# A hybrid encoder step on one core: memory rows normed inside the last fox pair, forget gates in two products per block

### What is the reference?

```python
h = rms(x)
u, c_gate, b_gate, q, k, v, f_logit, q_mem = split(h @ w_in)
logf = log_sigmoid(f_logit + b_f)              # 8 columns, one for each fox head
cum = cumsum(concat(past_logf, logf))          # along the rows
y_fox = softmax(q @ k / 8 + cum_q - cum_k, causal) @ v      # 8 heads x 64
kv = rms(mem, g_mem) @ w_mem_kv                # 256 memory rows
y_mem = softmax(q_mem @ mem_k / 8) @ mem_v     # 4 heads x 64
x = x + concat(y_conv, y_fox, y_mem) @ w_out
```

### What does the change do?

- Forget gates: the high and the low part of the gate weights (8 columns each) stand side by side in one stationary tile, columns 0 to 7 and 64 to 71. TensorE makes two products per block instead of three; VectorE copies rows 64 to 71 of the bank out and adds them to rows 0 to 7 with the bias. The low weight now meets the low activation as well.
- The copy of the past log row goes ahead of the step that makes `f_e`, and the semaphore counts move with it.
- Forget rows are turned behind the third projection of the first fox pair (`n == 2`), not behind the second.
- The squares of the memory rows are made ahead of the last of three copies of row maxima in the last fox pair, into the exponentials' tile; their mean stands behind the fourteenth row maximum on VectorE, the estimate of the root on ScalarE behind exponential 14 (counted from 0), and the scaling on VectorE ahead of the first quotient of that pair.
- The memory rows are turned behind the first product of the memory pair instead of the second, second half first.

```diff
         wfr = sb("wf_raw", [P, KT, FH], F32, cs)
-        wfh = sb("wf_hi", [P, KT, P], F32R, cs)
-        wfl = sb("wf_lo", [P, KT, P], F32R, cs)
+        wfx = sb("wf_hi_and_lo", [P, KT, P], F32R, cs)
...
-            pool.memset(wfh[:, :, :].bitcast(F32), 0.0).then_inc(fg["wsplit"], 1)
-            pool.memset(wfl[:, :, :].bitcast(F32), 0.0).then_inc(fg["wsplit"], 1)
+            pool.memset(wfx[:, :, :].bitcast(F32), 0.0).then_inc(fg["wsplit"], 1)
...
             pool.memset(cin[:, 0:2], 0.0).then_inc(fg["wsplit"], 1)
+            pool.wait_ge(fg["wsplit"], 3)
+            pool.wait_ge(fg["wloaded"], 32)
+            pool.tensor_copy(wfx[:, :, 0:FH], wfr[:, :, :]).then_inc(fg["wsplit"], 1)
             pool.wait_ge(fg["wsplit"], 4)
-            pool.wait_ge(fg["wloaded"], 32)
-            pool.tensor_copy(wfh[:, :, 0:FH], wfr[:, :, :]).then_inc(fg["wsplit"], 1)
-            pool.wait_ge(fg["wsplit"], 5)
-            pool.tensor_tensor(wfl[:, :, 0:FH], wfr[:, :, :], wfh[:, :, 0:FH].bitcast(F32), ALU.subtract)\
+            pool.tensor_tensor(wfx[:, :, HD:HD + FH], wfr[:, :, :], wfx[:, :, 0:FH].bitcast(F32), ALU.subtract)\
...
             split_second(1, 2)
-            for h in range(2):
-                pool.wait_ge(mp["hi"], h + 1)
+            for h in (1, 0):
+                pool.wait_ge(mp["hi"], 2 - h)
...
             def last_mix_hi():
...
                 act.activation(hh[:, KT - 1, :], mixf[:, :], ACT.Copy).then_inc(MIX["hi_last"], 1)
+            def memory_squares(b0):
+                act.wait_ge(mp["loaded"], 32)
+                act.wait_ge(A["pv"], b0)
+                for t in range(2):
+                    if t:
+                        act.wait_ge(mp["act"], t)
+                    act.activation(PRT[:, 0:2, :].rearrange("p a n -> p (a n)"), memtok[t], ACT.Square,
+                                   accum_out=tiny[:, t:t + 1]).then_inc(mp["act"], 1)
             def attend(g):
...
                 for x in range(3):
+                    if (g, x) == (NG - 1, 2):
+                        memory_squares(b0)
...
                     exps(n)
+                    if (g, n) == (NG - 1, 14):
+                        act.wait_ge(mp["dve"], 1)
+                        rough(mp["act"], 2, tiny[:, 2:4], tiny[:, 14:16])
...
-            def memory_rough():
-                act.wait_ge(mp["loaded"], 32)
-                for t in range(2):
-                    if t:
-                        act.wait_ge(mp["act"], t)
-                    act.activation(vT[:, 0:D], memtok[t], ACT.Square, accum_out=tiny[:, t:t + 1]).then_inc(mp["act"], 1)
-                act.wait_ge(mp["dve"], 1)
-                rough(mp["act"], 2, tiny[:, 2:4], tiny[:, 14:16])
-            def memory_hi():
-                for h in range(2):
-                    act.wait_ge(mp["dve"], 5 + h)
-                    act.activation(memh[:, 4 * h:4 * h + 4, :], memf[h], ACT.Copy).then_inc(mp["hi"], 1)
+            def memory_hi(h):
+                act.wait_ge(mp["dve"], 6 - h)
+                act.activation(memh[:, 4 * h:4 * h + 4, :], memf[h], ACT.Copy).then_inc(mp["hi"], 1)
             def mem_squares(p, m):
...
             def mem_pairs():
-                memory_rough()
...
                 mem_rough(0, 0)
+                memory_hi(1)
                 mem_squares(0, 1)
-                memory_hi()
+                memory_hi(0)
...
                 dve.wait_ge(fg["proj"], c + 1)
-                dve.tensor_scalar(fz[:, s:s + w], bank(5 + c, w, FH), bfor[:, 0:1], None, ALU.add).then_inc(fg["dve"], 1)
+                b = 512 * (5 + c)
+                dve.tensor_copy(fe[:, s:s + w], PS[HD:HD + FH, b:b + w]).then_inc(fg["low"], 1)
+                dve.wait_ge(fg["low"], c + 1)
+                dve.scalar_tensor_tensor(fz[:, s:s + w], PS[0:FH, b:b + w], bfor[:, 0:1], fe[:, s:s + w], ALU.add, ALU.add)\
+                   .then_inc(fg["dve"], 1)
+            dve.wait_ge(fg["past"], 1)
+            dve.tensor_copy(FL[:, SEQ:SEQ + PAST], bank(1, PAST, FH)).then_inc(fg["dve"], 1)
...
             dve.scalar_tensor_tensor(fe[:, :], fz[:, :], -1.0, fz[:, :], ALU.mult, ALU.max).then_inc(fg["dve"], 1)
-            dve.wait_ge(fg["past"], 1)
-            dve.tensor_copy(FL[:, SEQ:SEQ + PAST], bank(1, PAST, FH)).then_inc(fg["dve"], 1)
             def memory_gain():
-                for k in range(KT):
-                    dve.wait_ge(mp["turned"], k // 2 + 1)
+                for k in (4, 5, 6, 7, 0, 1, 2, 3):
+                    dve.wait_ge(mp["turned"], (k + 4) % KT // 2 + 1)
+                    if k == 0:
+                        dve.wait_ge(MIX["stored"], 16 * MEMV)
...
                 dve.tensor_tensor(hl[:, b, :], src, hh[:, b, :].bitcast(F32), ALU.subtract).then_inc(MIX["lo"], 1)
+            def memory_mean():
+                dve.wait_ge(mp["act"], 2)
+                dve.tensor_scalar(tiny[:, 2:4], tiny[:, 0:2], 1.0 / D, None, ALU.mult).then_inc(mp["dve"], 1)
+            def memory_scaled():
+                dve.wait_ge(mp["act"], 4)
+                rstd(mp["dve"], 1, tiny[:, 2:4], tiny[:, 14:16], tiny[:, 12:14])
+                for t in range(2):
+                    dve.tensor_scalar(memtok[t], memtok[t], tiny[:, 12 + t:13 + t], None, ALU.mult)\
+                       .then_inc(mp["scaled"], 1)
             def attend(g):
...
                     smax(n)
+                    if (g, n) == (NG - 1, 13):
+                        memory_mean()
+                if g == NG - 1:
+                    memory_scaled()
...
                     mixed(x)
-            def memory_scaled():
-                dve.wait_ge(mp["act"], 2)
-                dve.tensor_scalar(tiny[:, 2:4], tiny[:, 0:2], 1.0 / D, None, ALU.mult).then_inc(mp["dve"], 1)
-                dve.wait_ge(mp["act"], 4)
-                rstd(mp["dve"], 1, tiny[:, 2:4], tiny[:, 14:16], tiny[:, 12:14])
-                for t in range(2):
-                    dve.tensor_scalar(memtok[t], memtok[t], tiny[:, 12 + t:13 + t], None, ALU.mult)\
-                       .then_inc(mp["scaled"], 1)
             def mem_normed(p, m):
...
             def mem_pairs():
-                memory_scaled()
+                memory_gain()
                 mem_normed(0, 0)
-                dve.wait_ge(MIX["stored"], 16 * MEMV)
-                memory_gain()
...
             def forget_gates():
-                pe.wait_ge(fg["wsplit"], 6)
+                pe.wait_ge(fg["wsplit"], 5)
...
                     for k in range(KT):
-                        mm = split3(pe, bank(5 + c, w), wfh[:, k, :], wfl[:, k, :], hh[:, k, s:s + w],
-                                    hl[:, k, s:s + w], k == 0, k == KT - 1)
+                        pe.matmul(bank(5 + c, w), wfx[:, k, :], hh[:, k, s:s + w], start=k == 0, stop=False)
+                        mm = pe.matmul(bank(5 + c, w), wfx[:, k, :], hl[:, k, s:s + w], start=False, stop=k == KT - 1)
...
             def turn_memory():
                 pe.wait_ge(mp["scaled"], 2)
-                for k in range(KT):
+                for k in (4, 5, 6, 7, 0, 1, 2, 3):
...
                         if n == 1:
-                            pe.wait_ge(fg["dve"], 5)
+                            pe.wait_ge(fg["dve"], 4)
...
                         turn_past()
-                    if g == 0 and n == 1:
+                    if g == 0 and n == 2:
...
                 mm.then_inc(A["proj"], 1)
-                if (p, n) == (0, 1):
+                if (p, n) == (0, 0):
...
```

More of the change, by code:

```diff
@@ L245, in hybrid_step @@
         NORM = {1: semaphores("norm", "squares sums mean rough dve hi lo")}
-        fg = semaphores("forget", "wloaded wsplit proj dve act past turned copied stored")
+        fg = semaphores("forget", "wloaded wsplit proj low dve act past turned copied stored")
         W = semaphores("w_mixer", "loaded hi lo")
@@ L1399, in forget_log @@
             def forget_log():
-                act.wait_ge(fg["dve"], 4)
+                act.wait_ge(fg["dve"], 5)
                 act.activation(fe[:, :], fe[:, :], ACT.Exp, scale=-1.0).then_inc(fg["act"], 1)
@@ L2147, in conv_step @@
                     if p == 0 and it == 0:
-                        dve.wait_ge(fg["wsplit"], 4)
+                        dve.wait_ge(fg["wsplit"], 3)
                     if p == 0 and it:
```

### What does the profiler show before the change?

How to read it: one execution, slowest core, us unless ns; L and a number is a source line. 1 busy time by engine, 2 the same in 40 slices (tenths; PEclk the granted TensorE clock), 3 DMA queues, 4 the chain that set the end, 5 groups by cost and what they waited for, 6 DMA issues and landing times.

```text
span 2073.3 us, 35667 instructions
## 1 busy us (share of the span) xinstructions
PE 2019.5 (97%) x14062; PEld 1929.0 (93%) x14062; DVE 1342.2 (65%) x2065; ACT 967.8 (47%) x1643; POOL 452.5 (22%) x225
## 2 busy tenths in 40 slices
PE   5999999999999999999999999999999999999998
PEld 5999999999999999877868779999999999999997
DVE  7999647994415673656666785699965599623323
ACT  6556434654334431445445572266544466533423
POOL 0000000003665744011011342000000000266662
PEclk8999999999999999999999999999999999999999
DMA  7554324555746344621111244064523265474732
GB/s 228 132 148 134 102 64 132 161 155 183 238 162 224 133 156 42 100 78 37 52 48 52 62 159 141 9 203 138 154 85 93 83 189 144 156 259 167 247 133 114
DMA packets 296852, 274.51 MB, mean 132 GB/s; under 512 B 29864, under 2 KB 238888, under 8 KB 296432
## 3 DMA queue, kind: packets, MB, share of 16 engines
q1 hardware_dynamic: 296688, 272.25, 43.7%
HBM read 222.41 MB, written 49.80 MB: 131 GB/s over the span
## 4 chain that ended last, share of the span: by engine, by line
PE 87%; DVE 6%; ACT 3%; issue 1%; another core or an unknown queue 0%; DVEq 0%; ACTq 0%
PE banks L277 26%; PE banks L278 26%; PE banks L279 26%; PE banks L2814 3%; DVE scores_minusF L2245 1%; PE banks L2782 1%; PE banks L2783 1%; PE banks L2736 1%; ACT k_hi_twice L1436 1%; ACT head_r L1121 0%; DVE head_rstd L1738 0%; DVE head_rstd L1736 0%; DVE head_rstd L1740 0%; DVE kT L2210 0%
## 5 line engine op out<-in xcount | busy, mean ns | idle before, releaser
L277 PE MATMUL banks<-hforms_hi,w_hi 128*128 128x264 f32 x2112 | 601.4, 285 | 10.8 <-DVE hforms_lo L1940 6.8
L278 PE MATMUL banks<-hforms_lo,w_hi 128*128 128x264 f32 x2112 | 601.6, 285 | 0.0
L279 PE MATMUL banks<-hforms_hi,w_lo 128*128 128x264 f32 x2112 | 600.3, 284 | 0.0
L1001 POOL TENSOR_TENSOR w_lo<-w_raw,w_hi 128x1024 fp32r<-128x1024 f32 x132 | 321.5, 2439 | 1196.6 <-ACT w_hi L1231 1196.6
L277 PEld LDWEIGHTS banks<-hforms_hi,w_hi 128*128 128x128 f32 x2112 | 398.1, 188 | 14.5 <-issue 7.9
L279 PEld LDWEIGHTS banks<-hforms_hi,w_lo 128*128 128x128 f32 x2112 | 397.4, 188 | 0.0
L278 PEld LDWEIGHTS banks<-hforms_lo,w_hi 128*128 128x128 f32 x2112 | 397.1, 188 | 0.1
L277 PE MATMUL banks<-acts_a,w_hi 128*128 128x352 f32 x960 | 309.9, 323 | 0.0
L279 PE MATMUL banks<-acts_a,w_lo 128*128 128x352 f32 x960 | 309.2, 322 | 0.0
L278 PE MATMUL banks<-acts_a,w_hi 128*128 128x352 f32 x960 | 309.0, 322 | 0.0
L1231 ACT ACTIVATE w_hi<-w_raw 128x1024 fp32r<-128x1024 f32 x132 | 139.5, 1058 | 282.9 <-PE banks L279 259.9
(11 more groups left out here) (343 smaller groups left out, 3560.1 us busy)
## 6 DMA issues: line engine op xcount, KB each, us to landing
w_raw<-in_w_ffn_down SPq DMA_DIRECT2D x132, 512.0 KB, 3.7
w_raw<-in_w_ffn_gate SPq DMA_DIRECT2D x76, 512.0 KB, 5.3
w_raw<-in_w_ffn_up SPq DMA_DIRECT2D x76, 512.0 KB, 5.1
act_rows<-act_f SPq DMA_DIRECT2D x44, 528.0 KB, 3.0
acts_f<-act_rows SPq DMA_DIRECT2D x66, 352.0 KB, 4.1
w_raw<-in_w_in SPq DMA_DIRECT2D x20, 512.0 KB, 5.7
x_spill<-xT SPq DMA_DIRECT2D x4, 2112.0 KB, 10.0
xT<-x_spill SPq DMA_DIRECT2D x6, 1408.0 KB, 9.1
```

Of the source, the lines that this page charges most:

```text
L277: eng.matmul(out, w_hi, x_hi, start=first, stop=False, skip_group_check=added)
L278: eng.matmul(out, w_hi, x_lo, start=False, stop=False, skip_group_check=added)
L279: return eng.matmul(out, w_lo, x_hi, start=False, stop=last, skip_group_check=added)
L1001: pool.tensor_tensor(wlo[:, wd_slot(e), :], raw[:, wd_slot(e), :], whi[:, wd_slot(e), :].bitcast(F32), ALU.subtract)\
```

### How long did it take before?

| what | before |
|---|---|
| median of 3 runs | 2075.93 us (2075.45 to 2077.22) |
| profiled execution: time, span | 2075.1 us, 2073.3 us |
| TensorE, VectorE, ScalarE, GpSimd busy | 97%, 65%, 47%, 22% of the span |
| chain that ended last | TensorE 87%, VectorE 6%, ScalarE 3% |
| granted TensorE clock, 842.6 to 847.0 us | 0.61 |
| granted TensorE clock, 832 to 842.6 and 847 to 860 us | 1.00 |
| ScalarE's fifteenth exponential of the last fox pair ends | 1151.84 us |
| GpSimd splits weights in the last fox pair | from 1152.50 us on, 5.34 us of 1152 to 1158 |

### What did the forecast say?

TensorE, busy 97% of the span, was taken to bound the kernel. About 5 us gained at the forget gates, with the memory stage even or losing about 1 us, made 4.2 us together: 2071.7 us, range 2068.5 to 2075.2.

### What happened to the run time?

The kernel needs nearly the same time, 0.19% more.

The kernel after took 2081.64 us, the median of 20 runs (2075.13 to 2084.85); the kernel before took 2076.62 us in 20 runs (2075.17 to 2078.46). The ratio is 1.0019 with a 95% interval of 1.0012 to 1.0025: slower, by about 0.2%; the medians lie 5.0 us apart. The spread differs too: 9.7 us after, 3.3 before. The five shortest runs after (2075.13 to 2077.30 us) have a mean granted TensorE clock of 0.993 to 0.995, the five longest (2083.34 to 2084.85 us) one of 0.990 to 0.992. The profiled execution is one of the long ones, 2084.41 us, at a clock of 0.990, so what its trace shows is more than an average run lost.

A forecast was written before the change was run, and what follows sets the result against it.

The forecast's parts named there:

- the wait and its place: Last fox pair: TensorE's small weighing product needs the first quotient, held behind the norm on VectorE; TensorE stands 2.4 to 5 us.
- the 3.03 us that the early norm gains at the memory rows: Memory rows: TensorE stands 3.03 us for the scaled rows; the early norm removes that.
- the stage: Memory stage, early norm against the wait at the weighing product: comes out even or loses about 1 us.
- the sentence on the slower side: GpSimd holds VectorE through both subtractions, TensorE stands 8 us before the weighing, its clock falls after: about 2078 us.
- the norm's last steps on VectorE: After ScalarE's fifteenth exponential and the estimate, about 2.2 us; first quotient ends near 1158.6, or later while GpSimd is subtracting.
- The dropped third product: Forget gates: 24 of the 72 products go, at 0.162 us each, which saves 3.9 us.
- The wait of 0.74 us for the negated sums: Behind the second projection TensorE stands 0.74 us; with a third projection in front the wait nearly goes.
- the products after the small transposes: Forget rows: the next products take 0.49 us instead of 0.32, at a granted clock of 0.61.
- the clock's loss there: Stretch behind the second projection and small transposes: some 1.9 us more lost, half of the clock's loss counted as gain.
- The wait of the second projection for the past row: VectorE has three more copies and its chain hardly starts earlier, so the second projection may stand 0.5 us.

### Why was the prediction wrong?

The forecast was 2071.7 us, with a range of 2068.5 to 2075.2 and faster as the likeliest side. Measured were 2081.64 us, a ratio of 1.0019 to the kernel before, which took 2076.62 us beside it.

**The main cause.** At the end of the last fox pair TensorE stands 5.8 us for the first quotient, and the clock it is granted falls from 1.00 to 0.50 meanwhile; TensorE then works at 0.50 for some 13 us. In the trace, which is of a long run (2084.41 us), between the weighing of the first head's sample block and the last group of weighings lie 22.07 us where there were 9.87: 6.0 us of the difference are the wait, 6.2 us the slower clock (from the weighing that waited to the last group it took 13.75 us instead of 7.50). With the scaling of the memory rows moved behind that quotient, and nothing else changed, the stretch took 9.87 us again and the kernel 2074.51 us, 0.9981 of the kernel before (2078.33 us in that comparison); with the estimate of the root six exponentials earlier it took 2073.98 us, 0.9980. By these ratios the wait and the clock behind it cost about 8 us in an average run. The whole change with that one wait taken away is faster by 3.8 and 4.4 us, about the 4.2 us that were forecast for it with the wait; that does not bear out the forecast's sum, which counted more at the forget gates and a loss at the wait.

**The step that failed: what the wait costs.** The prediction saw the wait and its place: the scaling ahead of the first quotient, the estimate behind the fifteenth exponential, the small weighing that needs the quotient. It sized the wait at 2.4 to 5 us and, against the 3.03 us that the early norm gains at the memory rows, let the stage come out even or 1 us worse; its own numbers give from 0.6 us better to 2 us worse. The wait was 5.8 us, and the sum had no term for the clock after it, which in the trace doubled the price. The fall of the clock stood only in the sentence on the slower side, with about 2078 us, and there it was coupled to a wait of 8 us. With GpSimd's splitting of the second memory pair's weights held until the first quotient was stored, a wait of 2.09 us was followed by the same fall: the granted clock was 0.52 in the 6 us from 1159.0 us on, and the time 2078.22 us, 0.9997 of before. So even the low end of the forecast wait was not free of it.

The clock goes with part of the spread. Of the 20 runs after, 2075.13 to 2084.85 us, the five shortest had mean clocks of 0.993 to 0.995 and the five longest 0.990 to 0.992. A clock lower by 0.003 over 2080 us is 6.2 us, an estimate from these numbers, and as much as the trace shows in the one stretch. Spread alone proves little, though: the two kernels without the wait spread over 2.7 and 3.5 us in 11 runs each, but the kernel before, which has no such wait either, over 5.8 us in its 33 runs beside them.

The five shortest runs after took 2075.13 to 2077.30 us. An estimate for the wait alone, with no fall of the clock, is 2078.7 us (0.9981, the ratio with the scaling behind the quotient, of 2076.62 us, and 6.0 us more), so in these runs the wait itself was probably shorter. The traces hint at why: GpSimd's first split of that stretch starts when its weights have come by DMA. It began 1.4 us ahead of the weighing of the first head's sample block in the kernel after, and 0.2 us behind it in the kernel with the scaling behind the quotient, an edit of VectorE's order alone. This is not shown, as there is no trace of a short run.

The granted clock was 1.00 and 0.50 in the long stretches, its two levels of 2.4 and 1.2 GHz, and in between only where a stretch holds a change. The Trainium skill, "TensorE: Matmul & The Clock Gate", Part 1, gives the same two levels and says that the point of change varies from run to run. The traces agree on the levels; whether the point of change varies between runs of one kernel no trace here shows, as there is one of each.

**GpSimd's part.** The prediction reckoned about 2.2 us for the norm's last steps on VectorE, "or later while GpSimd is subtracting". From the first of these steps to the end of the scaling they took 5.7 us (1149.92 to 1155.62). A scaling of 128x1024 takes 0.75 us alone; the first took 2.95 us, beside a GpSimd subtraction that ran from 1151.27 to 1153.64. With GpSimd's splitting of weights held back they took 0.76 and 0.75 us and the wait of TensorE shrank from 5.8 to 2.1 us. So some 3.7 us of the wait were GpSimd's. The forecast had the rest about right, 2.4 us, and allowed GpSimd 2.6 us at most (2.4 to 5). The Trainium skill, "SBUF — State Buffer", section "Who interferes with whom", says that VectorE in a two-port mode and GpSimd hold a shared pair of ports for a whole instruction, while the other one is blocked. The trace agrees: the first scaling ended 0.5 us behind the end of the subtraction (1154.18 and 1153.64), the second 0.5 us behind the end of the copy that followed it on GpSimd (1155.62 and 1155.08), and reciprocals that read PSUM took 3.36 us beside GpSimd as without it.

**The forget gates: the mechanism right, the sum too large.** The dropped third product was worth what the prediction said: from the first to the last block's first product the gates took 7.4 us instead of 11.2, 3.8 us where 3.9 were forecast. The wait of 0.74 us for the negated sums went too, and the products after the small transposes ran at 0.32 instead of 0.49 us, in all five traces with this part. The forecast put the clock's loss there at 1.9 us and counted half of it; 4.4 us at a clock of 0.61 are 1.7 us lost, and all of it went. About 5 us in all were forecast; the traces show 1.8 to 3.6 us, and with the forget part alone the kernel took 2076.34 us, 2.0 us less than the kernel before in that comparison (0.9990, interval 0.9981 to 0.9999). The wait of the second projection for the past row was forecast at 0.5 us and was 0.85 us. What the sum left out is ScalarE: the squares of the first projection stand behind the exponential and the logarithm of the gates in its order, and since VectorE's chain for the gates starts no earlier while TensorE is 3.6 us ahead, TensorE now waits 1.67 us for these squares. In the trace of the kernel after these terms add up, an estimate, to 3.7 us (3.8, 0.7 and 1.7 less 0.85 and 1.67) where 3.6 were gained; why the four other traces gained only 1.8 to 2.6 us is open.

**The memory rows themselves.** The wait of 3.03 us ahead of the second memory query product did go. Of it 1.6 us were kept; 0.94 us came back as a wait of the key product for GpSimd's low parts and 0.3 us as a wait of the transposes for the last quotient. Neither was in the forecast, which put its whole loss on the weighing.

### What carries over to other kernels?

Work that is moved into the idle time of an engine that runs in order also moves its wait ahead of all that follows on that engine: look for the first result behind the new place that the busiest engine needs, and count from when the moved work's own input arrives, not from when the engine is idle. Here one place on VectorE, or six exponentials on ScalarE, turned 0.2% slower into 0.2% faster. Where TensorE would stand even 2 us in a stretch of short products, count what a halved clock may cost behind the wait beside the wait itself: here 3.1 us behind a wait of 2.09 us, 6.2 us behind one of 5.8.

### What did the runs show that was not expected?

- The length of a wait alone did not decide the clock. Ahead of the second memory query product of the kernel before TensorE stood 3.03 us, and the clock was 1.00 in the 6 us that follow; with GpSimd's splitting held until the first quotient it stood 2.09 us among short weighings, and the clock was 0.52 in the 6 us from 1159.0 us on. What TensorE did before differs: unbroken query products and 16 transposes in the one, score and weighing products with small blocks between them in the other. Whether this is what decides was not tried. The kernel before, during its wait and behind it:

```profile
1175.90:1179.00 3.10, 0.07 (x2) 0.04 (x1) 2.95 (x8) 1.18 (x2) 0.55 (x1) 1.00 0.00 0
1179.00:1185.00 6.00, 6.00 (x39) 5.79 (x40) 2.03 (x3) 3.26 (x6) 5.36 (x4) 1.00 0.00 0
```

- The two-column mean of the memory rows on VectorE took 1.00 us (from 1134.54) in the kernel after and 0.17 us before. It ended at 1135.54, at the end of a GpSimd subtraction that ran from 1133.15 to 1135.52: here even a step of 128x2 was held to the end of a long one.

```profile
1134.54 1.00 DVE L2204 TENSOR_SCALAR tiny<-tiny 128x2 f32<-128x2 f32 x1
1133.15 2.37 POOL L1008 TENSOR_TENSOR w_lo<-w_raw,w_hi 128x1024 fp32r<-128x1024 f32 x1
```
